# Row maxima and sums of two attention stages in tiles of their own, with a store of their own

## The edit

For groups 0 and 1 the place `o` shrinks to the 512 floats of outputs. The negated maxima and the sums go to a tensor `stats` with four places of 8 floats, used in turn. SyncE stores outputs and statistics with two DMAs per tile, and there is one semaphore for each of the two output places. VectorE waits for the stores of two tiles before ahead of a tile's first output copy, and no longer ahead of its first maximum. Group 2 keeps its layout and its wait. What is computed is the same.

```diff
--- before.py
+++ after.py
@@ -844,7 +844,11 @@
         sb = lambda t, shape: ctx.enter_context(nc.sbuf_tensor(f"{name}_{t}", shape, F32))
         prob = [sb(f"prob{i}", [P, 2 * P]) for i in range(2)]
         pT = [sb(f"pT{i}", [P, 2, P]) for i in range(2)]
-        o = [sb(f"o{i}", [P, HW + 2 * heads]) for i in range(2)]
+        apart = finish.stats_apart
+        o = [sb(f"o{i}", [P, HW if apart else HW + 2 * heads]) for i in range(2)]
+        kept = sb("stats", [P, 4, 2 * heads]) if apart else None
+        stats = lambda b: kept[:, b % 4] if apart else o[b % 2][:, HW:HW + 2 * heads]
+        finish.kept = kept
         rs = sb("rs", [P, 4])
         s = {t: c.sem(f"{name}_{t}") for t in "mm nmax exp turn copy pv out tile".split()}
         S = [c.ps[0:2], c.ps[2:4]]
@@ -908,15 +912,15 @@
                     if u >= 2:
                         act.wait_ge(s["turn"], ends[u - 2])
                         act.wait_ge(s["exp"], u - 1)
-                    ot = o[b % 2]
+                    ot = stats(b)
                     for j in range(0, w, 512):
                         n = min(512, w - j)
-                        acc = ot[:, HW + heads + h:HW + heads + h + 1] if j == 0 else rs[:, 2 + u % 2:3 + u % 2]
+                        acc = ot[:, heads + h:heads + h + 1] if j == 0 else rs[:, 2 + u % 2:3 + u % 2]
                         ins = act.activation(prob[u % 2][:, j:j + n], S[u % 2][j // 512][:, 0:n], ACT.Exp,
-                                             bias=ot[:, HW + h:HW + h + 1], accum_out=acc)
+                                             bias=ot[:, h:h + 1], accum_out=acc)
                     if w > 512:
                         c.astep(act, ins)
-                        acc = ot[:, HW + heads + h:HW + heads + h + 1]
+                        acc = ot[:, heads + h:heads + h + 1]
                         ins = act.activation(acc, rs[:, 2 + u % 2:3 + u % 2], ACT.Identity, bias=acc)
                     ins.then_inc(s["exp"], 1)
 
@@ -943,14 +947,13 @@
                     b, h = units[u]
                     k0, nb, m0, mask = span(b)
                     dve.wait_ge(s["mm"], u + 1)
-                    if h == 0 and b >= 2:
+                    if h == 0 and b >= 2 and not apart:
                         dve.wait_ge(finish.used, finish.per_tile * (b - 1))
                     bank = S[u % 2][m0 // 4]
                     at = (m0 % 4) * P
                     w = mask.shape[1]
                     c.vstep(dve, dve.tensor_tensor(bank[:, at:at + w], bank[:, at:at + w], mask, ALU.add))
-                    ot = o[b % 2]
-                    nm = ot[:, HW + h:HW + h + 1]
+                    nm = stats(b)[:, h:h + 1]
                     if nb <= 4:
                         ins = dve.tensor_reduce(nm, S[u % 2][0][:, 0:nb * P], AX.X, ALU.max, negate=True)
                     else:
@@ -964,6 +967,8 @@
                     b, h = units[u]
                     ot = o[b % 2]
                     dst = ot[:, h * width:(h + 1) * width]
+                    if h == 0 and b >= 2 and apart:
+                        dve.wait_ge(finish.stored[b % 2], 32 * (b // 2))
                     src = O[:, h * width:(h + 1) * width]
                     dve.wait_ge(s["exp"], u + 1)
                     dve.wait_ge(s["pv"], u + 1)
@@ -993,6 +998,8 @@
 
 
 class Finish:
+
+    stats_apart = False
 
     turn_at = 1
 
@@ -1434,12 +1441,13 @@
 
 class StoreOutput(Finish):
 
+    stats_apart = True
+
 
 
     def __init__(self, c, g, w):
         self.c, self.g = c, g
-        self.used = c.sem(f"da{g}_stored")
-        self.per_tile = 16
+        self.stored = [c.sem(f"da{g}_stored{i}") for i in range(2)]
         self.w = w
         self.ada = (2, 4, None)[g]
         self.slots = [w[1][:, :, j * AW:(j + 1) * AW] for j in range(2)]
@@ -1509,8 +1517,11 @@
     def sync(self, sp, o, s):
         for b in range(NPR // P):
             sp.wait_ge(s["out"], DH * (b + 1))
-            sp.dma_start(self.c.dram["o_group"][self.g][sub_slice(self.g, b)], o[b % 2][:]).then_inc(self.used, 16)
-        sp.wait_ge(self.used, self.per_tile * (NPR // P))
+            group = self.c.dram["o_group"][self.g][sub_slice(self.g, b)]
+            sp.dma_start(group[:, 0:GW], o[b % 2][:]).then_inc(self.stored[b % 2], 16)
+            sp.dma_start(group[:, GW:], self.kept[:, b % 4]).then_inc(self.stored[b % 2], 16)
+        for i in range(2):
+            sp.wait_ge(self.stored[i], 32 * (NPR // P // 2))
 
 
 class StoreAndScore(StoreOutput):
```

## What the kernel has to compute

```python
DIL_GROUPS = ((128, 1), (512, 4), (2048, 16))
def dilated_prompt(q, k, v, span, dilation):
...
    sc = jnp.einsum('brnqhe,brnkhe->brnhqk', qs, kk).astype(jnp.float32) * e ** -0.5
...
    sc = jnp.where(valid[:, None], sc, NEG_INF)
    lse = jax.nn.logsumexp(sc, axis=-1)
    p = jnp.exp(sc - lse[..., None]).astype(v.dtype)
    o = jnp.einsum('brnhqk,brnkhe->brnqhe', p, vv)
...
def combine_groups(outs, lses):
    wts = jax.nn.softmax(jnp.stack(lses, axis=0), axis=0).astype(outs[0].dtype)
    o = jnp.einsum('gbsh,gbshe->bshe', wts, jnp.stack(outs, axis=0))
```

## The kernel as it stood

| what | value |
|---|---|
| measured time, median of 3 runs (lowest to highest) | 4096.83 us (4093.53 to 4099.88) |
| the profiled execution: its time, its span | 4101.83 us, 4100.0 us |
| mean granted TensorE clock | 0.935 |
| busy over the span: PE, DVE, ACT | 88%, 68%, 31% |
| attention stage of group 0, 709 to 785 us: PE, DVE, ACT busy | 56.97, 32.08, 28.00 us |
| the same: granted clock, DMA rate | 0.83, 130 GB/s |
| attention stage of group 1, 976 to 1056 us: PE, DVE, ACT busy | 52.25, 45.56, 24.39 us |
| the same: granted clock, DMA rate | 0.82, 212 GB/s |
| store of a tile, issue to landing, median: group 0, group 1 | 4.0 us, 5.6 us |
| 1 MB of adaLN weights, issue to landing, median: group 0, group 1 | 6.7 us, 7.9 us |

### One profiled run, no edit

How to read it: one execution, slowest core, us unless ns; L and a number is a source line. 1 busy time by engine, 2 the same in 40 slices (tenths; PEclk the granted TensorE clock), 3 DMA queues, 4 the chain that set the end, 5 groups by cost and what they waited for, 6 DMA issues and landing times.

```text
span 4100.0 us, 42593 instructions
## 1 busy us (share of the span) xinstructions
PE 3604.3 (88%) x13926; PEld 2304.7 (56%) x13926; DVE 2775.9 (68%) x6604; ACT 1276.6 (31%) x3313; POOL 887.7 (22%) x721
## 2 busy tenths in 40 slices
PE   6898899797897999988997777899999999999896
PEld 3555366685795977874453455345444454445443
DVE  2775553452545458877989999476697677877867
ACT  2565432332324324533222677211111111111111
POOL 0000000000001003413222223333334333333332
PEclk8998989898996999999999989999999999999997
DMA  4001111204213527858887678999999999999997
GB/s 168 7 1 43 30 42 61 89 32 172 85 60 126 189 86 282 312 223 358 322 317 288 269 303 329 411 411 409 395 402 410 407 411 372 406 399 410 380 361 272
DMA packets 262089, 1029.81 MB, mean 251 GB/s; under 512 B 28490, under 2 KB 105698, under 8 KB 175858
## 3 DMA queue, kind: packets, MB, share of 16 engines
q0 software_dynamic: 102464, 726.74, 44.9%
q1 hardware_dynamic: 139826, 290.75, 19.2%
q10 hardware_dynamic: 19584, 9.64, 0.8%
HBM read 979.92 MB, written 47.12 MB: 250 GB/s over the span
## 4 chain that ended last, share of the span: by engine, by line
PE 23%; DMA 14%; DVE 13%; issue 2%; ACT 2%; SPq 0%; POOL 0%; DVEq 0%; ACTq 0%; POOLq 0%
DMA ff_room<-in_v 9%; PE banks L3141 9%; PE banks L3127 8%; DVE ff_rows L2807 3%; PE banks L3116 3%; DMA ff_rows<-in_uv,pk_expert 2%; PE banks L3064 2%; DMA mx_x<-gates_dram 2%; DVE region L2773 1%; DVE mx_x L2833 1%; DVE pk_eq L2448 1%; DVE o_mla_tops L2453 1%; DVE ff_acc L2773 1%; DVE pk_eq L2451 1%; PE banks L3015 0%
## 5 line engine op out<-in xcount | busy, mean ns | idle before, releaser
L3141 PE MATMUL banks<-ff_room,mx_x 128*128 128x512 f32 x1536 | 704.9, 610 | 52.5 <-DMA ff_room<-in_v 33.3
L2807 DVE CUSTOM_DVE_ANT_0 ff_rows<-ff_rows,ff_h_row 128x1024 f32<-128x1024 f32 x588 | 696.6, 1221 | 74.8 <-DMA ff_rows<-in_uv,pk_expert 48.7
L3127 PE MATMUL banks<-mx_x,ff_room 128*128 128x384 f32 x2048 | 687.2, 490 | 13.1 <-ACT mx_x L2990 13.0
L2711 POOL DMA_INDIRECT ff_rows<-in_uv,region x324 | 412.5, 1273 | 818.1 <-DVE region L2773 540.5
L3127 PEld LDWEIGHTS banks<-mx_x,ff_room 128*128 128x128 f32 x2048 | 391.7, 192 | 314.2 <-issue 79.5
L3141 PEld LDWEIGHTS banks<-ff_room,mx_x 128*128 128x128 f32 x1536 | 299.2, 196 | 413.8 <-issue 344.6
L2711 POOL DMA_INDIRECT ff_rows<-in_uv,pk_expert x256 | 319.1, 1246 | 666.5 <-PE banks L3116 318.7
L3116 PE MATMUL banks<-ff_rows,o_mla_tops 128*128 128x512 f32 x664 | 328.0, 642 | 79.5 <-ACT o_mla_tops L2901 79.5
L2773 DVE SCALAR_TENSOR_TENSOR region<-ff_rows,ff_a,region 128x1024 f32<-128x1024 f32 x254 | 326.5, 1285 | 4.7
L2889 ACT ACTIVATE ff_gelu<-ff_dots 128x2 f32<-128x2 f32 x294 | 59.5, 202 | 769.5 <-DVE ff_dots L2807 769.3
L181 PE MATMUL banks<-d_w_high,h_high 128*128 128x512 f32 (+1 forms) x648 | 274.1, 423 | 21.9 <-DVE d_w_low L188 21.0
(11 more groups left out here) (504 smaller groups left out, 5869.9 us busy)
## 6 DMA issues: line engine op xcount, KB each, us to landing
ff_room<-in_uT SPq DMA_DIRECT2D x128, 512.0 KB, 15.0
ff_room<-in_v SPq DMA_DIRECT2D x128, 512.0 KB, 21.4
mx_x<-gates_dram SPq DMA_DIRECT2D x128, 192.0 KB, 17.4
d_w<-in_w_dil POOLq DMA_DIRECT2D x9, 2048.0 KB, 9.2
d_w<-in_w_ada POOLq DMA_DIRECT2D x16, 1024.0 KB, 6.9
mx_w<-in_w_gate SPq DMA_DIRECT2D x24, 512.0 KB, 5.4
gates_dram<-ff_rows SPq DMA_DIRECT2D x3, 4096.0 KB, 14.7
w_ada<-in_w_ada SPq DMA_DIRECT2D x8, 1024.0 KB, 9.7
```

Source lines behind the costliest of these rows:

```text
L2711: pool.indirect_dma_start(out=rows[r][:, :], out_offset=None, in_=IN["uv"][:, :], in_offset=bass.IndirectOffsetOnAxis(ap=at, axis=0))\
L2807: ins = dve.tensor_tensor_reduce(rows[r][:, 0:D], rows[r][:, 0:D], h_row[i % 2][:], 1.0, 0.0, ALU.mult, ALU.add, dots[:, place[B], j:j + 1])
L3127: ins = pe.matmul(SD[:, 0:ND], u[e % 4][:, k, :], hd[:, k, :], start=(k == 0), stop=(k == KD - 1))
L3141: ins = pe.matmul(Y[j][:, half], ad[e % 2][:, j * P:(j + 1) * P], v[e % 4][:, half_rows[half]], start=(e == 0), stop=(e == NK - 1))
```

## Measured

New time over old: 0.9878, so faster.

| | kernel before | changed kernel |
|---|---|---|
| measured time, median (lowest to highest) | 4098.35 us (4093.53 to 4104.9), 4 runs | 4048.66 us (4045.9 to 4050.99), 4 runs |
| ratio to before, 95% interval | | 0.9878 (0.9866 to 0.989) |
| span of the profiled execution | 4100.0 us | 4047.1 us |
| mean granted TensorE clock | 0.935 | 0.942 |
| group 0, first to last store of outputs | 715.1 to 784.5 us: 69.4 us | 713.0 to 756.1 us: 43.1 us |

The kernel is 49.7 us faster by the medians and 52.9 us by the two profiled spans. The two stretches between the first and the last store became 26.3 and 26.9 us shorter, some 53 us together, about what the spans gained. Outside them little moved: the first store went out 2.1 us earlier, and the stages behind gave about as much back.

A forecast was written before the change was run, and what follows sets the result against it. In two attention stages the order of waits, no full engine, sets the time. Between 41 us of bare waits and 66 us of full relief, with 5 to 8 us back, it expected 54 us gained: 4043 us, range 4031 to 4062 us.

The forecast's parts named there:

- the gain above the bare waits: Two attention stages: clock 0.54 in the 7 us behind a stop, 1.00 behind a short one; some 12 against 6.3 us a tile.
- 66 us of full relief: Attention stages: upper end of the gain, 12 tiles each going from 12 to 6.5 us.
- the bare 41 us of waits: Attention stages: lower end of the gain, only VectorE's 12 waits ahead of the maxima, 40.7 us, removed.
- The 5 to 8 us to be given back: Loss set against the gain for late loads and the last small store, 5 to 8 us.
- Room at the new place: Store issue to new wait: five outputs, about 8 us, against median landings of 4.0 and 5.6 us; most waits should vanish.
- some 280: Second attention stage: it moved 212 GB/s before and would want some 280 with the change.
- The way to the other side: Small stores land late, 12 tiles each wait some 5 us at their copy, stage end longer: 4115 us; chance of slower 0.02.

## Afterwards

### Why the prediction was right, and which of its terms were off

- **The cause.** VectorE could not begin the maxima of a tile before the store of two tiles earlier had landed, because the maxima lay in the same place as the outputs. In two attention stages this made 12 stops of 40.7 us in all, and the other engines stopped too: TensorE stood for 4.18 us at a stop of 4.58 us. The change moves the wait to the tile's first output copy, where one wait of 0.3 us is left. With the wait alone put back ahead of the maxima the kernel took 4110.5 us, against 4048.66 us for the changed one and 4098.35 us before: the place of the wait is the main cause and accounts for the whole gain. That run is 12 to 14 us slower than the kernel before (4096.31 us beside it on the same chip), as its stops are 7.3 us longer in sum and now end with the small store.
- **Not the separate store.** The separate tensor is only the means by which the wait can move. With a third output place in group 0 alone and the statistics left beside the outputs, the kernel took 4075.72 us beside 4096.31 us, and that stage's stores spanned 42.8 us against 69.4 us before and 43.1 us in the changed kernel.
- **The clock.** The forecast priced the gain above the bare waits, since behind a stop TensorE was granted 0.54 of its clock (mostly 1.2 GHz) and behind a short one 1.00 (2.4 GHz). That was right, and a run showed it: with the waits kept and TensorE given 4 otherwise useless products at 11 of the 12 stops, the clock stayed at 1.00 behind the stops and the kernel took 4083.15 us beside 4101.71 us. From one long stop of group 0 to the next it took 12.6 us before, 10.2 us with the clock kept, and in the changed kernel a tile took 6.3 us: 2.4 us of clock and 3.9 us of waiting. For the whole kernel the shares are less sharp: the 18.6 us hold 3.6 us of shorter stops and a loss where a short stop was filled, and with the 40.7 us of stops they come to more than the 49.7 us gained. The Trainium skill, "TensorE: Matmul & The Clock Gate", section "HAM oscillation — how this bites in real kernels", describes a matmul kernel whose waits for loads let the clock drop again and again, so that work resumes at the lower rate. The trace agrees: 0.54 was granted in the 7 us behind a stop of 4.15 us.
- **The sum.** The forecast took 54 us, between 66 us of full relief (12 tiles, each 5.5 us shorter) and the bare 41 us of waits. The 66 us were too much. They took all 12 places for stops of full length, while three were short ones: 1.35 us and 0.76 us in group 0, and 0.29 us in group 1. Nine times 5.5 us are 50 us, the three short stops held another 2.4 us, and the two stretches between first and last store gave some 53 us. The 5 to 8 us to be given back, for which the forecast named no row, were too much as well: late key loads held VectorE for 1.1 us, and TensorE's next stage began only 0.2 to 0.3 us later behind the last store in each group (4.7 and 4.8 us against 4.5 us in both). A relief too large and a loss too large offset each other, so that the closeness of the number is in part luck; 54 us was forecast, 49.7 us measured by the medians and 52.9 us by the profiled spans. Of the 3 us between those two, nothing can be said: single runs of the kernel before differ by 11 us.
- **Room at the new place.** The forecast put five outputs, about 8 us, between a store's issue and the copy that needs its place, against landings of 4.0 and 5.6 us. Measured after: 4.1 and 5.7 us median for the outputs' store, 5.8 and 6.5 us for the small one, 7.7 us at most, at a pace of 6.3 us a tile in group 0 and 6.1 to 6.9 us in group 1. The landings hardly grew though group 1 moved 303 GB/s instead of 196 GB/s between its first and last store. The largest landing is close to the 8 us: the slack is small. The second stage carried 292 GB/s where the forecast had said some 280.
- **The way to the other side** was that 128 rows of 32 B would land so late that each tile waited 5 us at its copy. From issue to landing they took 1.7 and 0.8 us longer than the large store in the medians, and were issued some 0.4 us behind it; the wait was 0.3 us once. Where the wait was put back ahead of the maxima, the same small store did cost: the stops grew from 40.7 to 48.0 us. The Trainium skill, "DMA: Bandwidth & Descriptors", section "Specifications", says that transfers below 512 B are done by read-modify-write. No run here isolates that; at the end of each stage, with only the last large and the last small store out, the small one landed in 1.8 us and the large one in 2.0 us.

### What to carry to other kernels

Look at which byte of a shared buffer sets its wait: a few statistics written early, in the same place as a large output written late, pull the wait for the store ahead by the distance between them, here three units of 1.6 us. Price a stop that recurs by the period of the loop with and without it, not by the wait's own row: here 6.3 us per tile of group 0 went away for stops of 4.2 to 4.6 us, because TensorE also came back at half its clock. And count the stops that are short before multiplying.

### What the runs showed of the hardware

- Useless work of 3.6 us on TensorE at stops of mostly about 4 us made the kernel 18.6 us faster (ratio 0.9958), and the clock behind the long stops stayed at 1.00 instead of 0.54; 3.6 us of the gain are shorter stops. At the long stops of group 0 the work outlasted the stop by 0.8 to 1.1 us and still ended 0.2 to 0.5 us before TensorE's next product. Twice that work, 7.0 us at the same stops, made the kernel slower than before (ratio 1.0058) at the same full clock. So it is not the end of VectorE's stop that such work has to keep clear of, but the moment at which TensorE's own next work is ready.
- A store of 128 rows of 32 B landed in 1.8 us at best and 5.8 to 6.5 us at the median, where the store of 256 KB ahead of it took 2.0 us at best and 4.1 to 5.7 us at the median: 64 times fewer bytes saved 0.2 us at best and nothing at the median.
